# Scan exponents in a hybrid decoder layer: the running sums spread per head by a selector column as the stationary operand

### What does this kernel compute?

```python
def ssd_scan(x, dt, A, Bm, Cm, h0, chunk):          # chunk = 128 tokens, 4 groups x 8 heads
    a_cs = jnp.cumsum(dts * A.reshape(SSD_GROUPS, SSD_HPG), axis=2)
    seg = a_cs[:, :, :, None] - a_cs[:, :, None]
    causal = jnp.tril(jnp.ones((chunk, chunk), dtype=bool))
    Lm = jnp.exp(jnp.where(causal[:, :, None, None], seg, -jnp.inf))
    cb = jnp.einsum('bclgn,bcsgn->bclsg', Cs, Bs)
    dx = dts[..., None] * xs
    y_diag = jnp.einsum('bclsg,bclsgh,bcsghp->bclghp', cb, Lm, dx)
    ...
```

### What was edited?

The sum that `seg` accumulates in a bank is the same. Before, its first matmul had a 128x128 block of ones for the group's partitions as the stationary operand and 4 heads of `R` as the moving one (512 columns). Now four matmuls of 128 columns, one for each head, take a selector column of the constants as the stationary operand, read with a step of zero as if it were 128 equal columns, and `rows` itself as the moving one. The accumulation is opened by the former second matmul. VectorE's step `rows`, the tile `R` and the semaphore `s_R` are gone; TensorE waits for ScalarE's copy of `rows` instead. Two short tiles of the sample part that lived in `R[1]` get a tile of their own, `hrm`.

```diff
-        R = [sb("R%d" % i, [128, 8, 128]) for i in range(2)]
+        hrm = sb("hrm", [128, 576])
...
-        H8, RM = (R[1][:].rearrange("p h l -> p (h l)")[:, i:j] for i, j in ((0, 512), (512, 576)))
+        H8, RM = (hrm[:, i:j] for i, j in ((0, 512), (512, 576)))
...
                 elif k == 'seg':
                     _, _, c, g = s
                     neg = cb[:, C_NEG:C_NEG + 128] if t != SMP else cb[:, C_NEGB:C_NEGB + 128]
-                    pe.wait_ge(s_R, t * 2 + c + 1)
+                    _, rb, ru = bank(('rows', t, c))
+                    pe.wait_ge(free[rb], fcount[rb, ru])
                     for h in range(2):
                         bk, b, u = bank(s + (h,))
                         open_bank(u, b)
-                        T.matmul(bk[:, 0:512], lhsT=cb[:, C_OG + g * 128:C_OG + (g + 1) * 128], rhs=R[c % 2][:, h * 4:h * 4 + 4, :], start=True, stop=False)
                         T.matmul(bk[:, 0:512], lhsT=rows[:, c, 128:256], rhs=cb[:, C_MU + g * 8 + h * 4:C_MU + g * 8 + h * 4 + 4].unsqueeze(2).to_broadcast([128, 4, 128]),
-                                 start=False, stop=False)
+                                 start=True, stop=False)
+                        for i4 in range(4):
+                            m = C_MU + g * 8 + h * 4 + i4
+                            T.matmul(bk[:, i4 * 128:(i4 + 1) * 128], lhsT=cb[:, m:m + 1].to_broadcast([128, 128]), rhs=rows[:, c, 0:128], start=False, stop=False, skip_group_check=True)
                         T.matmul(bk[:, 0:512], lhsT=ident, rhs=neg.unsqueeze(1).to_broadcast([128, 4, 128]), start=False, stop=True).then_inc(full[b], 1)
...
-                elif k == 'rows':
-                    c = s[2]
-                    x = t * 2 + c
-                    _, b, u = bank(s)
-                    dve.wait_ge(free[b], fcount[b, u])
-                    if x >= 2:
-                        _, sb_, su_ = bank(('seg', (x - 2) // 2, c, 3, 1))
-                        dve.wait_ge(full[sb_], su_)
-                    V.tensor_tensor(out=R[c % 2][:], in0=rows[:, c, 0:128].unsqueeze(1).to_broadcast([128, 8, 128]),
-                                    in1=cb[:, C_M8:C_M8 + 8].unsqueeze(2).to_broadcast([128, 8, 128]), op=ALU.mult).then_inc(s_R, 1)
```

More of the change, by code:

```diff
@@ L503, in build_program @@
         s_pm, s_rd, s_rln, s_rexp, s_og = (sem(x) for x in ("s_pm", "s_rd", "s_rln", "s_rexp", "s_og"))
-        s_lnd, s_pa, s_R, s_dx, s_ebc, s_ssq, s_cm, s_h0 = (sem(x) for x in ("s_lnd", "s_pa", "s_R", "s_dx", "s_ebc", "s_ssq", "s_cm", "s_h0"))
+        s_lnd, s_pa, s_dx, s_ebc, s_ssq, s_cm, s_h0 = (sem(x) for x in ("s_lnd", "s_pa", "s_dx", "s_ebc", "s_ssq", "s_cm", "s_h0"))
         s_y, s_ysq, s_rsn, s_yn = (sem(x) for x in ("s_y", "s_ysq", "s_rsn", "s_yn"))
```

### Where does the old version spend its time?

How to read it: one execution, slowest core, us unless ns; L and a number is a source line. 1 busy time by engine, 2 the same in 40 slices (tenths; PEclk the granted TensorE clock), 3 DMA queues, 4 the chain that set the end, 5 groups by cost and what they waited for, 6 DMA issues and landing times.

```text
span 2909.2 us, 63688 instructions; the slowest of 8 cores (2876.9 to 2909.2 us)
## 1 busy us (share of the span) xinstructions
PE 2341.0 (80%) x19460; PEld 1605.9 (55%) x19730; DVE 2078.8 (71%) x4601; ACT 1526.5 (52%) x3533; POOL 324.2 (11%) x587
## 2 busy tenths in 40 slices
PE   2457779898999898998999989999999899664334
PEld 1225556565666566666575656666666666432224
DVE  3337568888888888787887878888888878533435
ACT  2235446565656565655566656565666565431101
POOL 1001001010101010101010101010101010023220
PEclk9778899999999999999999999999999999785556
DMA  8767878567656665555666666665656555499886
GB/s 155 159 157 196 236 191 293 207 226 228 232 189 232 218 230 189 210 201 200 222 217 211 213 217 220 204 228 203 227 194 232 182 205 206 139 300 186 168 172 192
DMA packets 192159, 602.92 MB, mean 207 GB/s; under 512 B 36836, under 2 KB 113636, under 8 KB 131720
## 3 DMA queue, kind: packets, MB, share of 16 engines
q0 software_dynamic: 95840, 502.91, 55.5%
q1 hardware_dynamic: 95992, 95.94, 10.6%
HBM read 572.32 MB, written 70.39 MB: 221 GB/s over the span
## 4 chain that ended last, share of the span: by engine, by line
PE 38%; DMA 23%; DVE 23%; issue 10%; ACT 4%; DVEq 1%; SPq 1%; POOL 1%; ACTq 0%; another core or an unknown queue 0%; POOLq 0%
PE bank L601 16%; DMA wbf<-wbuf 10%; PE bank L693 6%; PE bank L666 3%; PE bank L684 3%; PE bank L855 3%; DMA sss<-hT 2%; DVE yt L1458 2%; DVE S L1475 2%; DVE Pt L1383 2%; DVE yt L1453 2%; DMA sss<-mT 2%; DMA sss<-xin 2%; DMA sss<-Sb 1%; DVE o L1395 1%
## 5 line engine op out<-in xcount | busy, mean ns | idle before, releaser
L601 PE MATMUL bank<-hT,wbuf 128*128 128x259 bf16 (+2 forms) x5504 | 720.1, 280 | 62.6 <-DVE k L1264 32.1
L1374 DVE SCALAR_TENSOR_TENSOR acc<-bank,prm_sb,acc 128x256 f32<-128x256 f32 x1152 | 539.0, 481 | 180.0 <-ACT acc L1038 96.3
L601 PEld LDWEIGHTS bank<-hT,wbuf 128*128 128x128 bf16 x5504 | 530.7, 101 | 192.0 <-issue 79.4
L1595 POOL DMA_DIRECT2D wbuf<-wbf x416 | 221.2, 532 | 2112.7 <-PE bank L601 987.8
L693 PE MATMUL bank<-wbuf,hT 128*128 128x512 bf16 x992 | 242.5, 383 | 30.0 <-DMA wbuf<-wall 20.1
L855 PE MATMUL bank<-ynT,wbuf 128*128 128x256 bf16 (+1 forms) x2176 | 253.3, 270 | 4.9 <-DMA wbuf<-wall 4.9
L1054 ACT ACTIVATE xbcT<-acc,prm_sb 128x256 bf16<-128x256 f32 (+1 forms) x408 | 203.3, 498 | 102.9 <-DVE acc L1374 100.4
L1038 ACT ACTIVATE acc<-bank,prm_sb 128x256 f32<-128x256 f32 x384 | 179.0, 470 | 116.8 <-PE bank L601 114.0
L855 PEld LDWEIGHTS bank<-ynT,wbuf 128*128 128x128 bf16 x2176 | 204.2, 98 | 46.0 <-issue 10.0
L1081 ACT ACTIVATE Pt<-bank 128x512 bf16<-128x512 f32 x248 | 134.6, 597 | 129.7 <-PE bank L722 129.6
L1117 ACT ACTIVATE Eb<-bank 128x512 bf16<-128x512 f32 x264 | 152.5, 604 | 60.9 <-PE bank L790 56.7
(11 more groups left out here) (235 smaller groups left out, 4347.5 us busy)
## 6 DMA issues: line engine op xcount, KB each, us to landing
wbuf<-wbf POOLq DMA_DIRECT2D x416, 1024.0 KB, 7.0
xin<-xp SPq DMA_DIRECT2D x64, 512.0 KB, 9.1
wbuf<-wall POOLq DMA_DIRECT2D x26, 1024.0 KB, 10.2
wbf<-wbuf POOLq DMA_DIRECT2D x26, 1024.0 KB, 11.7
yp<-sttr SPq DMA_DIRECT2D x64, 256.0 KB
Sb<-sssm SPq DMA_DIRECT2D x8, 512.0 KB, 7.1
hT<-sssm SPq DMA_DIRECT2D x8, 512.0 KB, 6.1
mT<-sssm SPq DMA_DIRECT2D x8, 512.0 KB, 5.2
```

The lines of the kernel that those rows point to most:

```text
L601: i = T.matmul(bk[:, 0:n], lhsT=wbuf[ws][:, kc, cj * 128:(cj + 1) * 128], rhs=src[:, kc, 0:n], start=(kc == 0), stop=(kc == 7))
L1374: V.scalar_tensor_tensor(out=a, in0=src, scalar=w, in1=a, op0=ALU.mult, op1=ALU.add).then_inc(s_taps, 1)
L1595: G.dma_start(out=wbuf[w][:], in_=wbf[g] if t else wall[g]).then_inc(ld_w[w], 16)
```

### How long did it take before?

| what | value |
|---|---|
| time, median of 3 | 2895.48 us (2894.33 to 2899.17) |
| the profiled execution | 2911.33 us, span 2909.2 us |
| PE busy | 2341.0 us (80%) |
| DVE busy | 2078.8 us (71%) |
| ACT busy | 1526.5 us (52%) |
| L788, the second of the three `seg` matmuls | x264, 386 ns mean |

### Did it help?

Run time stayed within half a per cent, down by 0.23%.

The changed kernel takes 2892.30 us against 2896.61 us for the kernel before, medians of 19 runs each; the ratio is 0.9977, with a 95% interval of 0.9967 to 0.9987. That is 6.7 us less (2896.61 x 0.0023), where 16.5 us were forecast. A few of the runs had one die at a lower clock; the ratio leaves them out, the medians do not.

The account below looks back on a forecast made before the run. The prediction took TensorE to set the pace in a tile's first half and VectorE's chain from the second chunk's rows on; 19.5 less 3 gave 16.5 us saved, 2879 us, predicted as 2880 us, range 2862 to 2902 us.

Parts of the forecast that it names:

- the second chunk's expansion stands on the chain: VectorE's 1.22 us expansion into R heads each tile's VectorE-paced stretch, on the chain of waits; faster by over 0.2%: 0.66.
- the first chunk's expansion is worth little: In each tile's first half, where TensorE sets the pace, removing this VectorE expansion was said to be worth little.
- the chain gets the second expansion's whole 1.22 us in every tile, 19.5 us: In the VectorE-paced stretch the chain gains the expansion's full time, 16 x 1.22 = 19.5 us, some lost to other waits.
- The cost of four narrow matmuls, at most 3 us: On TensorE, four 128-column matmuls replace one of 512, 264 times: 264 x 0.01 = 3 us more at most.
- The other side, a step-zero load that is not hidden, 2925 us: TensorE's 1056 loads take 0.1 us each, not 0.055: 48 us more, about 2925 us; slower by over 0.2%: 0.15.

### Why the prediction missed: the direction held, the gain was sized at 2.5 times what came

**Main cause.** The change saved 6.7 us (2892.30 against 2896.61 us, ratio 0.9977) because it closed one hole a tile in TensorE, about 0.6 us long. Before, TensorE waited for VectorE ahead of one step of the scan, the output step `y` of the first chunk's third group (6.7 us over 12 tiles on core 5); afterwards that wait is absent, and TensorE itself is the chain there. In the changed kernel with an expansion that nobody reads put back on VectorE for the second chunk alone, the hole returned (the weight loads around it start 0.88 us apart, not 0.29) and the steady tiles grew by 0.58 us; with one put back for the first chunk alone, hole and tiles stayed as they were. TensorE did not wait for these expansions, so the cost is VectorE's time and not the wait for their result.

**That the time falls, since the second chunk's expansion stands on the chain: right.** Forecast was faster by over 0.2%, with 0.66. Measured were 0.23%, with an interval from 0.13% to 0.33%: the direction is clear, that it passed 0.2% is not.

**That the first chunk's expansion is worth little: right, it is worth nothing that can be seen.** With an unused one put back for the first chunk alone the kernel took 2890.41 us, ratio 0.9955. Its 17 x 1.22 us went into VectorE's wait for ScalarE's squares, which fell from 40.5 to 24.4 us in seven tiles.

**That the chain gets the second expansion's whole 1.22 us in every tile, 19.5 us: wrong, and this is the step that failed.** The prediction said that some would be lost to other waits inside the stretch and then put nothing for it in the sum. A place on the chain says that an operation is what is waited for now; it does not say how far the next thing is behind it. Here it was close. VectorE was ahead by 1.17 us, and 8 us later the mask on the attention's exponentials waited 0.43 us for ScalarE, which waited for a matmul of the busy TensorE. The third `y` of the tile came 0.66 us earlier, of which 0.61 us is the hole itself (the loads around it 0.90 us apart before, 0.29 after). At the tile's end 0.40 to 0.44 us were left. So the term is 16 x 0.42 = 6.7 us net of everything, or 8 to 9 us for the expansion alone (8.1 by the times of the two kernels with an unused expansion put back, whose intervals overlap a little, and 9.3 by their tiles), and not 19.5. How far the price bends was measured: with two unused expansions at the same place the kernel took 2917.05 us, ratio 1.0051; by the ratios the second cost 19.7 us, the first 8.1 us.

**The cost of four narrow matmuls, at most 3 us: right in size.** A bank's four take 0.223 us where one took 0.216; that is about 0.015 us for each unit of two banks, 0.12 us a tile, 2 us in all. A kernel with one wide matmul in their place (it mixes the heads and computes other exponents) took 2894.12 us, ratio 0.9980, and its tiles are 0.07 us shorter than the changed kernel's or as long, so the run does not resolve even this small cost. By the Trainium skill, TensorE: Matmul & The Clock Gate, section "Wait — 56ns, not 53.3ns?", there is a fixed 2.5 ns for every matmul at full clock, 55.6 ns for 128 columns and 215.7 ns for 512: four less one would be 6.7 ns a bank as an estimate from that page, and the trace agrees (about 7 ns).

**The other side, a step-zero load that is not hidden, 2925 us: did not happen.** The 1056 loads took 95/98/152 ns (min/median/max), as did the loads of an ordinary operand. The Trainium skill, TensorE: Matmul & The Clock Gate, section "Weight-path perf modes — Fast Weight Load (FWL) and DoubleRow", puts the column steps that its fast load takes at -1,023 to 1,024 elements, which has zero in it; the trace agrees as far as the durations tell.

**What stays open.** Between the third `y`, 0.66 us earlier, and the tile's end, 0.42 us earlier, something is given back. In the steady tiles whose clock is not low at 93 us, the lead of TensorE's weight loads is 0.69 us from the third `y` to 91 us into the tile and 0.44 us from 95 us on; it shrinks ahead of the small matmuls L647, where TensorE waits 0.37 us for VectorE's tile `alo` in 5 of the 13 such tiles of the changed kernel and in none of the 9 before. And in 9 of the 40 steady tiles TensorE waits 0.9 to 2.1 us about 50 us into the tile, behind VectorE's write into a staging buffer of the output, where it waits 0.23 us in most; in the kernel before that wait is long in 1 of 40 tiles (0.8 us). No run here separated these, nor the few tenths by which the low-clock stretches shift against the work.

### What carries over to other kernels?

Before pricing an operation on the chain by its length, look for the engine that is nearly as late: here the gain followed the hole that the operation makes in the busiest engine (0.54 us of idle time, 0.6 us from load to load, for an operation of 1.22 us), and the hole is printed beside the instruction that ends it. Check on a second core that the record of the matmul in front of it is not missing: on the slowest core it was, and the same hole read 0.86 us. If an engine waits for something else just before an operation, as VectorE did for the squares ahead of the first expansion, removing the operation moves its time into that wait. One more unused copy on top of the operation prices only what more would cost (13 to 20 us here); what its removal brings (8.1 us) is learned by removing it, by putting an unused copy back in its place, or from the holes.

### What did the runs show of the hardware?

A stationary operand made of one column read at step zero loads as fast as a plain 128x128 block: 98 ns in the median for both, with matmuls of 128 columns starting every 0.056 us behind it (median of the changed kernel's trace). A selector can so be spread over the array without storing or making it.

The length of a tile takes a few distinct values. Two tiles of the kernel before on core 5, each with a 5 us window at the same place in it (window, its length, PE, PEld, DVE, ACT, POOL busy, granted clock, DMA share, GB/s):

```profile
1506.91:1648.71 141.80, 132.97 (x1129) 91.21 (x1127) 118.20 (x261) 89.06 (x203) 13.74 (x26) 0.99 0.63 217
1598.50:1603.50 5.00, 4.29 (x53) 3.58 (x54) 4.20 (x17) 3.54 (x12) 0.54 (x1) 1.00 0.00 0
```

```profile
1933.78:2077.01 143.23, 134.22 (x1129) 92.08 (x1127) 118.77 (x262) 89.33 (x203) 13.74 (x26) 0.98 0.62 215
2026.50:2031.50 5.00, 5.00 (x51) 3.97 (x49) 4.05 (x15) 2.74 (x9) 0.53 (x1) 0.66 0.14 23
```

With the same work (1127 loads) the second tile is 1.43 us longer; 0.36 us of that is there already at the third `y` (40.30 against 39.94 us into the tile). The granted clock fell to 0.66 on average in its window, a part of it at 1.2 GHz, with TensorE busy for all 5 us, where the first stayed at 2.4 GHz. About 20 us earlier both tiles have a stretch at low clock too (0.79 on average over 8 us), next to TensorE's longest wait of the tile, 2.4 us for VectorE's normalized rows. The step of 1.1 us between the medians of tiles with and without the low clock at 93 us is larger than the 0.42 us that the change saves in each, so single tiles of two kernels can't be compared unless their clock is the same.
